# Placing the last expert unit's rows on chip, and reading the other rows back while it runs

**Profile.** The page is one execution under the profiler, slowest core; times in us unless marked ns, Lnnn a source line. Parts: engine busy times, 40 slices in busy tenths (PEclk is TensorE's granted clock), DMA queues, the critical chain, the costliest instruction groups (busy, mean ns, idle before and its releaser), DMA issues.

```text
span 1160.8 us, 16298 instructions
## 1 busy us (share of the span) xinstructions
PE 1093.8 (94%) x5691; PEld 700.4 (60%) x5691; DVE 562.6 (48%) x1011; ACT 317.0 (27%) x539; POOL 176.8 (15%) x255
## 2 busy tenths in 40 slices
PE   6999999989999999999999998899999899988985
PEld 4788888868667777778888777333333233322333
DVE  5776787745676788766564546221112111111114
ACT  4542322243334544342433242100000000000003
POOL 0000110000110323345000100122222122211220
PEclk9999999999999999999999998999999999999999
DMA  9423855720111222223132489989999999999975
GB/s 380 194 97 120 293 177 194 254 91 19 55 56 55 74 73 74 91 85 130 59 109 91 179 368 343 406 352 423 423 424 425 425 426 425 426 427 426 425 321 223
DMA packets 41981, 279.68 MB, mean 241 GB/s; under 512 B 7802, under 2 KB 8186, under 8 KB 30016
## 3 DMA queue, kind: packets, MB, share of 16 engines
q1 hardware_dynamic: 34496, 265.07, 57.3%
q0 software_dynamic: 7424, 13.80, 3.4%
HBM read 274.23 MB, written 13.40 MB: 248 GB/s over the span
## 4 chain that ended last, share of the span: by engine, by line
PE 73%; DMA 14%; DVE 7%; ACT 3%; issue 2%; SPq 0%; DVEq 0%; POOL 0%; ACTq 0%; POOLq 0%
PE psum L701 70%; DMA ering<-in_wb 8%; DMA ering<-in_wa 2%; DMA ada<-in_adaw 2%; DVE ring_lo L1538 1%; PE psum L717 1%; DVE amx L1809 1%; DVE sc L1798 1%; DMA xr<-token_rows,tabt 1%; ACT ring_hi L1235 1%; PE psum L1043 1%; PE psum L741 1%; DMA Hx<-in_xT 1%; DMA gat<-expert_rows 0%; ACT gth L1235 0%
## 5 line engine op out<-in xcount | busy, mean ns | idle before, releaser
L701 PE MATMUL psum<-ering,xs 128*64 128x512 f32 x1056 | 237.0, 599 | 18.7 <-DMA ering<-in_wb 9.1
L701 PE MATMUL psum<-Hhi,ring_hi 128*128 128x512 f32 x472 | 188.3, 399 | 0.1
L701 PE MATMUL psum<-Hlo,ring_hi 128*128 128x512 f32 x472 | 185.3, 393 | 0.2 <-DVE Hlo L1538 0.2
L701 PE MATMUL psum<-Hhi,ring_lo 128*128 128x512 f32 x472 | 183.1, 390 | 0.0
L701 PEld LDWEIGHTS psum<-ering,xs 128*64 128x64 f32 x1056 | 73.2, 137 | 160.9 <-issue 135.1
L1538 DVE TENSOR_TENSOR ring_lo<-ring,ring_hi 128x1024 fp32r<-128x1024 f32 x87 | 107.8, 1239 | 109.7 <-ACT ring_hi L1235 108.6
L1538 DVE TENSOR_TENSOR sg<-sg,psum 128x256 f32<-128x256 f32 x66 | 27.8, 421 | 236.8 <-ACT sg L1235 235.6
L701 PE MATMUL psum<-ering,at 128*64 128x512 f32 x528 | 119.5, 597 | 2.9 <-ACT at L1235 1.6
L1235 ACT ACTIVATE ring_hi<-ring 128x1024 fp32r<-128x1024 f32 x87 | 92.2, 1060 | 74.3 <-DMA ring<-in_stream 41.2
L701 PEld LDWEIGHTS psum<-Hhi,ring_hi 128*128 128x128 f32 x472 | 88.7, 188 | 22.7 <-issue 3.2
L701 PEld LDWEIGHTS psum<-Hhi,ring_lo 128*128 128x128 f32 x472 | 88.5, 188 | 19.7
(11 more groups left out here) (350 smaller groups left out, 1450.7 us busy)
## 6 DMA issues: line engine op xcount, KB each, us to landing
ering<-in_w SPq DMA_DIRECT2D x28, 2048.0 KB, 21.6
ering<-in_wb SPq DMA_DIRECT2D x28, 2048.0 KB, 27.8
ering<-in_wa SPq DMA_DIRECT2D x28, 2048.0 KB, 22.8
ring<-in_stream SPq DMA_DIRECT2D x87, 512.0 KB, 4.3
ada_ring<-in_stream SPq DMA_DIRECT2D x32, 512.0 KB, 3.7
ada<-in_adaw SPq DMA_DIRECT2D x4, 2048.0 KB, 10.8
Am<-decay_rows POOLq DMA_DIRECT2D x8, 512.0 KB, 4.5
gat<-expert_rows SPq DMA_DIRECT2D x4, 1024.0 KB, 8.0
```

What stands on the lines that cost most here:

```text
L701: return nc.tensor.matmul(out, lhsT, rhs, start=start, stop=stop)
```

**Starting point.**

| | us |
|---|---|
| median of 3 runs | 1161.71 (1161.13 to 1163.18) |
| profiled execution, its time | 1162.66 |
| profiled execution, its span | 1160.8 |
| TensorE busy | 1093.8 (94%) |
| VectorE busy | 562.6 (48%) |
| ScalarE busy | 317.0 (27%) |
| GpSimd busy | 176.8 (15%) |
| mean granted TensorE clock | 0.994 of full speed |

**Reference program.**

```python
idx, wts = _route(t, w_router, router_bias)      # two experts and two weights for each of 512 tokens
...
    def expert_block(args):
        xb, e = args
        return (jax.nn.silu(xb @ w1[e]) * (xb @ w3[e])) @ w2[e]
...
y_rows = yb.reshape(-1, d)[dest] * wts.reshape(-1)[order][:, None].astype(t.dtype)
return jnp.zeros_like(t).at[tok].add(y_rows)
...
x = x + mod[5][:, None] * f.reshape(b, s, d)
return _rmsnorm(x, final_norm_w)
```

**Patch.** The last unit of side 0 is treated apart. Its rows are no longer scattered. TensorE first turns the routing into a column: eight products of two columns (`onep` times the weighted last column of `oneb`, in `wl`) give the weight of each of its 64 rows, and a shift and a mask of the table give each row's token. VectorE makes `placed` from them, a matrix of 128 x 512 that holds the row's weight at its token and zeros elsewhere, right after unit 1's `token_columns`. After the loop TensorE multiplies `placed` with the last `ysb`: rows 0 to 63 into banks 4 and 5 together with the first half of the residual, rows 64 to 127 into bank `c` together with its second half. The residual of channels 0 to 511 is now a product with the identity that accumulates, instead of a transpose.

All other rows are read back once the last unit's `up_and_gate` is over (it frees the part of `ering` under `gat`) and the scatter before the last has landed. As the last unit's rows in the buffer are never written, the buffer is zeroed ahead by eight DMAs of 128 rows, issued by SyncE with the gate tiles of the second branch. The product on constants after the transposes is gone.

```diff
--- before.py
+++ after.py
@@ -421,7 +421,10 @@
     w32b = at("w32b", m0, [P, NCH, NE]); m0 += 512
     g8 = at("g8", m0, [P, 6, NCH, 8]); m0 += 768
     sml = at("sml", 193728 + C_LE * 4 + 256, [P, 16, NCH])
+    wl, wlast, tokf, toki = at("wl", m0, [P, 8, 2]), at("wlast", m0 + 64, [P, 1]), at("tokf", m0 + 96, [P, 1]), at("toki", m0 + 128, [P, 1], U32)
+    held = at("held", m0 + 160, [P, 8, 1])
     cnt = at("cnt", m0, [P, 4, NE]); m0 += 512
+    placed = at("placed", 193728 + C_LE * 4, [P, S])
     ucat = at("ucat", m0, [P, 4, 2 * NE]); m0 += 1024
     slotf = at("slotf", m0, [P, 2, NCH]); m0 += 32
     wts = at("wts", m0, [P, 2, NCH]); m0 += 32
@@ -627,6 +630,12 @@
                 sp.dma_start(CT[:, :], consts).then_inc(const_in, 16)
             if x == ("xbc", 2):
                 sp.dma_start(cs[:, :, :], cossin).then_inc(cs_in, 16)
+            if x[0] == "gate" and x[1] == MIX_ORDER[1]:
+                d = x[2]
+                if d == 0:
+                    sp.wait_ge(const_in, 16)
+                sp.dma_start(ybuf[d * P:d * P + P, :].rearrange("p (a n) -> p a n", a=4),
+                             CT[:, C_MASK:C_MASK + 2 * P].unsqueeze(1).to_broadcast([P, 4, 2 * P])).then_inc(const_in, 16)
             if x == ("fu", 2):
 
                 job_full(sp, ("kc",))
@@ -660,6 +669,7 @@
             job_read(sp, ("h2tr", c))
             sp.dma_start(h2d[c * P:(c + 1) * P, :], h2t[:, c, :]).then_inc(h2_out, 16)
         job_full(sp, ("g2",))
+        sp.wait_ge(const_in, 16 + 16 * KD)
         for q in range(2):
             sp.dma_start(gfr[q][:, :], gfin[:, q * S:q * S + S]).then_inc(const_in, 16)
         sp.wait_ge(h2_out, 16 * NCH)
@@ -681,8 +691,10 @@
                         chosen(j, k, e)
 
         nh = sp.value_load(nbk[0:1, 0:1], min_val=0, max_val=MAXU)
-        for h, last in enumerate((n, nh)):
-            sp.wait_ge(y_out[h], last * 16 + 16)
+        sp.wait_ge(h_full[0], n)
+        sp.sem_inc(rows_home, 1)
+        for h, last in enumerate((n, nh + 1)):
+            sp.wait_ge(y_out[h], last * 16)
             sp.sem_inc(rows_home, 1)
         for c in range(NCH):
             sp.dma_start(gat[:, :, c, :], ybuf.rearrange("(k c p) n -> p k c n", k=2, p=P)[:, :, c, :]
@@ -1175,6 +1187,10 @@
         n = pe.value_load(nbk[0:1, 1:2], min_val=1, max_val=MAXU)
         act_turn(0, 1)
         down(0, 0, 1, 16)
+        pe.wait_ge(bex_ready, 2)
+        for i in range(8):
+            ins = mm(bk(7)[:, 0:2], onep[:, i, :], wl[:, i, :], i == 0, i == 7)
+        ins.then_inc(full[7], 1)
         up_and_gate(0, 1, 2, 16, True)
         tokens_in(0, 1)
         tokens_in(1, 1)
@@ -1211,20 +1227,26 @@
                                         down(1, j, k + 1, here)
                                     down(0, j, u + 1, here)
 
+        def residual(out, c, first):
+
+            for k in range(4):
+                mm(out[:, k * P:k * P + P], H[:, first + k, c * P:c * P + P], ID, k == 0, False)
+
+        for c in range(2):
+            residual(bk(4 + c), c, 0)
+        pe.wait_ge(y_read[0], n + 1)
         for c in range(NCH):
             b = 4 + c % 2
             if c >= 2:
                 pe.wait_ge(xrow_ready, c - 1)
-            for k in range(4):
-                ins = nc.tensor.transpose(bk(b)[:, k * P:k * P + P], H[:, k, c * P:c * P + P], ID)
-            ins.then_inc(xrow_full, 1)
-        mm(bk(NCH - 1), ID, CT[:, C_GE:C_GE + S], True, True)
+                residual(bk(b), c, 0)
+            mm(bk(b), placed[0:HALF, c * P:c * P + P], ysb[0][0:HALF, :], False, True).then_inc(xrow_full, 1)
+            residual(bk(c), c, 4)
+            mm(bk(c), placed[HALF:P, c * P:c * P + P], ysb[0][HALF:P, :], False, False)
         pe.wait_ge(dgw_ready, 1)
         for c in range(NCH):
             pe.wait_ge(gat_in[c], 16)
-            mm(bk(c), dgw[:, 0, c, :], gat[:, 0, c, S:D], True, False)
-            for k in range(4):
-                mm(bk(c)[:, k * P:k * P + P], H[:, 4 + k, c * P:c * P + P], ID, False, False)
+            mm(bk(c), dgw[:, 0, c, :], gat[:, 0, c, S:D], False, False)
             mm(bk(c), dgw[:, 1, c, :], gat[:, 1, c, S:D], False, True).then_inc(fin2_ready, 1)
 
 
@@ -2085,10 +2107,24 @@
         v.wait_ge(route_done, 3)
         nh = v.value_load(nbk[0:1, 0:1], min_val=0, max_val=MAXU)
         n = v.value_load(nbk[0:1, 1:2], min_val=1, max_val=MAXU)
+        v.wait_ge(tab_ready, 8)
+        last = bass.ds(n * 2 - 2, 1)
+        link(V_.tensor_scalar(toki[:, :], tabd[:, last], 1, None, ALU.arith_shift_right))
+        link(V_.tensor_scalar(toki[:, :], toki[:, :], S - 1, None, ALU.bitwise_and))
+        link(V_.tensor_copy(tokf[:, :], toki[:, :]))
+        link(V_.tensor_scalar(held[:, :, :], oneb[:, :, last], 0.0, None, ALU.not_equal))
+        TT(wl[:, :, :], held[:, :, :].to_broadcast([P, 8, 2]), hb(wts[:, :, :].rearrange("p k c -> p (k c)"), 2), ALU.mult).then_inc(*t(bex_ready))
+        t.settle()
         rows_out(0, 1, 1)
         silu_times(0, 2)
         token_columns(0, 1)
         token_columns(1, 1)
+        v.wait_ge(full[7], plan[("tab",)][1] + 1)
+        v.wait_ge(y_out[1], 16)
+        link(V_.tensor_copy(wlast[:, :], bk(7)[:, 0:1]))
+        for c in range(NCH):
+            link(V_.tensor_scalar(placed[:, c * P:c * P + P], um[:, 3 * NTAB:3 * NTAB + P], float(c * P), tokf[:, 0:1], ALU.add, ALU.is_equal))
+        link(V_.tensor_scalar(placed[:, :], placed[:, :], wlast[:, 0:1], None, ALU.mult))
         with v.Fori(0, MAXU // TRIO) as i:
             with v.If(i * TRIO + 1 < n):
                 for a in range(SLOTS):
@@ -2125,7 +2161,7 @@
 
             v.wait_ge(std3, c + 1)
             if c == 0:
-                v.wait_ge(const_in, 48)
+                v.wait_ge(const_in, 48 + 16 * KD)
             link(V_.reciprocal(rs3[:, 2, c:c + 1], rs3[:, 1, c:c + 1]))
             for q in range(2):
                 o = slice(q * S, q * S + S)
@@ -2234,6 +2270,8 @@
 
         for h in range(2):
 
+            if h == 0:
+                g_.wait_ge(const_in, 16 + 16 * KD)
             G_.tensor_copy(idx[:, 2 + h:3 + h], QC[:, Q_DUMP:Q_DUMP + 1]).then_inc(idx_ready[2 + h], 1)
             g_.wait_ge(idx_ready[2 + h], 1)
             scatter(h, CT[:, C_GE:C_GE + S])
@@ -2263,15 +2301,16 @@
                                     with g_.If(k < nh):
                                         g_.wait_ge(xt_full[1], k + 2)
                                         gather(1, bass.ds(u * 2 + 2 * TRIO + 1, 1), k + 3)
-                                with g_.If(k >= nh):
-                                    rows_home_at(0, bass.ds(u * 2, 1), u + 2)
                                 with g_.If(u + 1 < n):
+                                    with g_.If(k >= nh):
+                                        rows_home_at(0, bass.ds(u * 2, 1), u + 2)
                                     g_.wait_ge(xt_full[0], u + 1)
                                     gather(0, bass.ds(u * 2 + 6, 1), u + 2)
                                 with g_.If(k < nh):
                                     if heavy:
                                         rows_home_at(1, bass.ds(u * 2 + 1, 1), k + 2)
-                                    rows_home_at(0, bass.ds(u * 2, 1), u + 2)
+                                    with g_.If(u + 1 < n):
+                                        rows_home_at(0, bass.ds(u * 2, 1), u + 2)
 
     ctx.close()
```

**Forecast.** The prediction took the closing scatter and read back as on the path, replaced by longer TensorE work before the first finished chunk: 4.5 us there + 0.4 at the expert stage's start = 4.9, giving 1166.6 us, range 1163.2 to 1169.0.

**Effect.** The edit cost 0.54% of the run time.

| | before | after |
|---|---|---|
| median, us | 1161.71 (5 runs, 1160.83 to 1163.51) | 1167.78 (5 runs, 1166.57 to 1170.45) |
| ratio, 95% interval | | 1.0054 (1.0036 to 1.0072) |
| profiled execution: time, span | 1162.66, 1160.8 | 1170.45, 1168.5 |

The change makes the kernel slower by about 6.1 us; the forecast was 4.9 (1166.6, in a range of 1163.2 to 1169.0). The profiled execution of after is its longest, 2.7 us above its median, so the two spans differ by 7.7 us and not all of that is the change's. Four places carry what follows.

What follows compares the result with a forecast made beforehand.

Steps and rivals of the forecast that it cites:

- the relay: Kernel end: last rows scattered and read back, 2.75 + about 0.3 + 4.91 us on the path; claimed to leave it.
- F: Closing stage: moment chunk 0's last product in bank 0 is done; forecast 1151.8 against 1147.24, 4.5 us later.
- The sum for the block: TensorE's closing products up to F: 15.72 + 2.1 - 0.43 = 17.4 us, plus a last-record tail of 0.2.
- A change of mode: TensorE's closing block: switching between 64-row and 128-row work, taken as 0.15 us each, 14 changes, 2.1 us.
- The neighbouring pair: Closing block: chunk 0's upper-half and chunk 1's lower-half placed products overlap, hiding 0.43 us, bounds 0 and 0.86.
- the tail of 0.2: End of TensorE's closing block: the last record runs 0.2 us past its spacing (1.88 long at 1.72).
- The start of the expert stage: After unit 0: weight products, 2.05 us, nearly fit a 2.14 us wait; next gather makes it 0.4 late, 0 to 3.3.
- the prediction's own sign: Expert stage: the prediction called itself wrong if this stage shifts by more than a microsecond.
- Rival (3): Expert-stage start slips more, through gather or late VectorE operations: 1.5 to 3.3 us beyond 4.5, 1167.7 to 1169.5; chance 0.12.
- (1), free changes of mode: Closing block: mode changes cost nothing behind long products; F 2.4 us later, total 1164.5, or 1163.7 at the bound; chance 0.13.
- (2), placed products beside their neighbours: Closing block: placed products run wholly beside neighbours, leaving 8.84 us; F 4.0 us sooner, total 1157.7; chance 0.05.
- The hidden parts: Second branch's gate stage: eight half-megabyte zero writes cost nothing, some 10 us without that idle queue; GpSimd loses an unawaited scatter.

Runs made afterwards that it cites:

- the second set: The unaltered changed kernel run once more, on another chip, against the kernel before on that chip: 1168.34 us, ratio 1.0051 (1.0038 to 1.0063).

**Why the prediction was right, and where it was mis-sized.**

**Sign and mechanism.** Right: the relay left the path, and the placed products took more of TensorE's time than the relay had cost. Leaving the placed rows out, with the weight products that they need, turns +6 us into -4.0 us, and F - s falls from 17.90 to 7.83 us.

**The sum for the block.** Right as a whole, but in part by luck, as two terms are off and cancel. A change of mode costs 0.195 us, not 0.15: 14 of them 2.73 instead of 2.1. The neighbouring pair overlaps by all of 0.86 us, not 0.43. So 15.72 + 2.73 - 0.86 = 17.59, with the tail of 0.2 some 17.8, against 17.6 forecast and 17.90 seen. 512 columns with 64 rows of weights cost 0.86 us, as columns say. The Trainium skill, TensorEngine Tiling (Array Packing), section Tiling Modes, says that a change of mode drains the engine and that tiles operate independently. The trace agrees with each, at 0.195 us a change and at 1.06 us for the pair.

**What the block stands against.** F was to come 4.5 us later, counted from s. Against the profile shown, the first reciprocal is 19.27 - 14.43 = 4.84 us later after s. Against the mean of the four executions that close as before (15.00) it is 4.27. The forecast lies between; the granted clock behind the wait for `gat` makes the difference.

**The start of the expert stage.** This is the step that failed: "0.4 us late, between 0 and 3.3". In the means of the table it cost 26.31 - 24.41 = 1.9 us (1.7 against the three executions of before alone, 24.57; 2.1 if the two kernels with the products behind unit 4 are counted too). By the prediction's own sign, a shift of the expert stage by more than a microsecond, this part was wrong. The failing thought was that TensorE "stands 2.14 us later anyway". That wait belonged to one execution; its mean over the five is 0.96 us. Against that one execution the slip is indeed only 26.13 - 25.54 = 0.6 us. The products take 1.88 us, and for the gather behind them TensorE then waited 0.62, 0.70 and 1.26 us. Rival (3), a slip 1.5 to 3.3 us beyond the tail's 4.5, came true in size, near its lower end; with a cover that varies between 0 and 2.14 us, a chance of 0.12 was low for it. The measured median, 1167.78, lies in the forecast's own range (1165.5 to 1168.4) and at the edge of this rival's (1167.7 to 1169.5), so the time alone doesn't choose between them.

**Together.** 4.3 + 1.9 + 0.3 for the zero writes = 6.5 us, against 6.1 measured by the medians and 5.9 by the second set (1.0051). The intervals are wide, 1.0036 to 1.0072 (4.2 to 8.4 us), so the split between tail and start rests on the profiles and not on the times.

**The other rivals.** (1), free changes of mode: no, 0.195 us each; without them and without the pair's overlap the block is 1.9 us shorter. (2), placed products beside their neighbours: only where both use half of the rows, once in the block. The hidden parts were hidden, or nearly: the zero writes at 1.0001, with some 0.3 us in the mixers; VectorE's order kept its 12.2 us; `Xr`, the table load and the first square came ahead of F by 1.12 us, where the prediction had "under a microsecond".

**Open.** What makes the router stage take one of three lengths, and so whether it is the whole reason why the kernel without placed rows is 4.0 us faster and not 5.3 or more; whether moving the weight products behind unit 4 gains anything once the closing stage is shorter.

**What to carry to other kernels.**

A relay through memory at the end is not replaced for free: count what the engine that waited for it must now do, and in what order its first result falls out; here the same products in chunk order brought 31.5 us behind s down to 26.9. A wait of one or two microseconds that ends on a gather is no cover to book work under until a second execution shows it too. In this expert stage, which its stream of weights paces, a delay ahead of the stretch comes out whole at the end (378.1 to 378.9 us behind it, in fourteen profiles), while 1.8 us of products put inside it cost nothing that these profiles show.

**What had not been expected of the hardware.**

- Two float32 products of 512 columns, side by side in time and in different halves of the rows, take 1.06 us together, one alone 1.05.
- Behind a wait of 5.4 us TensorE's granted clock stayed low: 0.54 from 1144 to 1146 us in before and 1.00 behind that, 0.50 from 1140 to 1144 and 0.59 up to 1146 in its second execution (0.50 is the lower level, 1.2 GHz). From s to the first reciprocal these two differ by 1.0 us; after, which has no such wait, takes 19.27 us three times over.
- VectorE stands 3.73 us, in each of the fourteen profiles, and TensorE 0.93 to 1.08 us between their last work in the loop and the first instruction behind it, and waits in that time for nothing that the profile shows.
- The router stage took 29.6, 31.2 and 32.6 us in three executions of the same changed kernel, and 1.4 of the 7.7 us between the first two profiles come from it.
